# Attention in units of one head, 16 query columns and 8 rows, with the output kept in SBUF

## The diff under test

A unit is now one head, 16 query columns and 8 query rows (128 queries) over 32 key columns. There are 256 units, as there were steps. Local scores lie in up to four groups of 4 key rows by 32 columns, each against the 4 or 8 rows of queries that can see it: 384 columns, or 320 for the first and last block of rows. GpSimd copies the keys of a column block into a tile of their own, once for 16 units. The bias is added in place in PSUM, and one exponential covers local and context scores. In the value product the probabilities are the weights and 65 columns of values move, one of them ones. Four units share one reciprocal, one product, two transposes and one copy into yS. The Hyena half of y and the output weights are loaded during attention, and the band matrices are stored by GpSimd's queue in half-size pieces.

```diff
+KB_START = [0, 8, 24, 32]
+QUARTERS = [(0, 0, 4), (1, 0, 8), (2, 0, 8), (3, 4, 8)]
+def key_quarters(rb):
+    return [q for q in QUARTERS if not (rb == 0 and q[0] == 0) and not (rb == 7 and q[0] == 3)]
+TABLE_OFF = [384, 0, 0, 0, 0, 0, 0, 704]
...
-                self.m = [sb("bd_m%d" % i, [128, 8, 640], BF16, st) for i in range(2)]
-                self.ld, self.mk, self.st = S("bd_ld"), S("bd_mk"), SS("bd_st", 2)
+                self.m = [sb("bd_m%d" % i, [128, 4, 640], BF16, st) for i in range(2)]
+                self.ld, self.mk, self.st = S("bd_ld"), S("bd_mk"), SS("bd_st", 2, True)
...
-            def sp_store(self, j):
-                sp.wait_ge(*self.mk.at(8 * (j + 1)))
-                sp.dma_start(out=bandM[j], in_=self.m[j % 2][:].rearrange("x q m -> x (q m)")).then_inc(
+            def pool_store(self, j):
+                pool.wait_ge(*self.mk.at(4 * (j + 1)))
+                pool.dma_start(out=bandM[j // 2][:, (j % 2) * 2560:(j % 2 + 1) * 2560], in_=self.m[j % 2][:].rearrange("x q m -> x (q m)")).then_inc(
                     self.st[j % 2].up(16), 16)
...
+        def mixer_open(stack):
+            H["yS"] = sb("o_y", [128, KC, T], BF16, stack, "right")
+            H["wo"] = sb("o_w", [128, KC, D], BF16, stack, "right")
...
+                kx = [sb("a_kx%d" % i, [128, 64, 32], BF16, st) for i in range(3)]
+                vt = [sb("a_v%d" % i, [128, 16, 4, 130], BF16, st) for i in range(2)]
+                vC = [sb("a_vC%d" % i, [128, 2, 130], BF16, st) for i in range(2)]
+                tab = [sb("a_t%d" % i, [128, 2, 1024], F32, st) for i in range(2)]
+                PT = [sb("a_P%d" % i, [128, 640], BF16, st) for i in range(4)]
+                yq = [sb("a_yq%d" % i, [128, 2, 128], BF16, st) for i in range(2)]
+                rec = [sb("a_rec%d" % i, [128, 2, 2], F32, st) for i in range(2)]
...
+                def unit(n):
+                    return n // 64, (n // 16) % 4, (n // 2) % 8, n % 2
+                def local(rb):
+                    return sum(16 * (q1 - q0) for _, q0, q1 in key_quarters(rb))
...
+                    sp.dma_start(out=qj[b][:], in_=qT[cs, :]).then_inc(at_in[b].up(16), 16)
+                    sp.dma_start(out=kj[b][:], in_=kT[cs, :]).then_inc(at_in[b].up(16), 16)
+                    sp.dma_start(out=kcj[b][:], in_=kcT[cs, :]).then_inc(at_in[b].up(16), 16)
+                    if j < 2:
+                        sp.wait_ge(*at_one.at(4))
+                    sp.dma_start(out=vC[b][:, :, 1:129], in_=vc_d[:, cs].rearrange("(i p) c -> p i c", p=128)).then_inc(
+                        at_in[b].up(16), 16)
+                    vsrc = v_d[:, cs].rearrange("(m r x) c -> r x m c", r=4, x=64)
+                    for cb in range(4):
+                        for rr in range(4):
+                            sp.dma_start(out=vt[b][32 * rr:32 * rr + 32, :, cb, 1:129],
+                                         in_=vsrc[rr, KB_START[cb]:KB_START[cb] + 32]).then_inc(at_in[b].up(16), 16)
+                def sp_table(t):
+                    if t >= 2:
+                        sp.wait_ge(*at_e.at(16 * (t - 1)))
+                    sp.dma_start(out=tab[t % 2][:], in_=rpb_t2[t // 4, t % 4]).then_inc(at_tab[t % 2].up(16), 16)
                 def sp_prog():
                     sp_load(0)
+                    sp_table(0)
+                    sp_table(1)
+                    bands.sp_load()
                     sp_load(1)
...
+                    for kc in range(4):
+                        sp.dma_start(out=yS[:, kc, :], in_=yT[kc * 128:(kc + 1) * 128, :]).then_inc(at_y4.up(16), 16)
+                    for t in range(2, 16):
+                        sp_table(t)
+                        if t in (5, 9):
+                            sp_load(t // 4 + 1)
+                def pool_prog():
+                    for hf in range(2):
+                        pool.dma_start(out=wo[:, :, hf * 512:(hf + 1) * 512], in_=wcols(w_out, hf * 512, 512)).then_inc(
+                            at_wo.up(16), 16)
+                    for t in range(16):
+                        pool_keys(t)
+                        bands.pool_build(t)
+                        bands.pool_store(t)
+                def pool_keys(t):
+                    j, cb = t // 4, t % 4
+                    if cb == 0:
+                        pool.wait_ge(*at_in[j % 2].at(320 * (j // 2 + 1)))
+                    if t >= 3:
+                        pool.wait_ge(*at_s.at(16 * (t - 2)))
+                    kv = kj[j % 2][:].rearrange("d (r x) -> d r x", x=64)
+                    pool.tensor_copy(out=kx[t % 3][:], in_=kv[:, :, KB_START[cb]:KB_START[cb] + 32]).then_inc(
+                        at_kx.up(), 1)
...
+                def pe_scores(n):
+                    j, cb, rb, hh = unit(n)
+                    b, hp, k = j % 2, slice(64 * hh, 64 * hh + 64), 2 * (n % 3)
+                    if n % 64 == 0:
+                        pe.wait_ge(*at_in[b].at(320 * (j // 2 + 1)))
+                    if n >= 3:
+                        pe.wait_ge(*at_p.at(n - 2))
+                    t = n // 16
+                    if n % 16 == 0:
+                        pe.wait_ge(*at_kx.at(t + 1))
+                    kv = kx[t % 3][hp, :, :].rearrange("d r x -> d (r x)")
+                    qv = qj[b][hp, :].rearrange("d (r x) -> d r x", x=64)
+                    c0 = k * 512 + 512 - local(rb)
+                    for c, q0, q1 in key_quarters(rb):
+                        r4 = 8 * rb - 4 + 4 * c
+                        w = 16 * (q1 - q0)
+                        pe.matmul(psall[:, c0:c0 + w], kv[:, 32 * r4:32 * r4 + 128],
+                                  qv[:, 8 * rb + q0:8 * rb + q1, 16 * cb:16 * cb + 16], start=True, stop=True)
+                        c0 += w
+                    for i in range(2):
+                        mm = pe.matmul(psall[:, c0 + 128 * i:c0 + 128 * (i + 1)], kcj[b][hp, 128 * i:128 * (i + 1)],
+                                       qv[:, 8 * rb:8 * rb + 8, 16 * cb:16 * cb + 16], start=True, stop=True)
+                    mm.then_inc(at_s.up(), 1)
+                def pe_values(n):
+                    j, cb, rb, hh = unit(n)
+                    b, q = j % 2, n // 4
+                    pe.wait_ge(*at_p.at(n + 1))
+                    if n % 4 == 0 and q >= 2:
+                        pe.wait_ge(*at_v.at(q - 1))
+                    o0 = 130 * ((n // 2) % 2) + 65 * hh
+                    parts, c0 = [], 0
+                    for c, q0, q1 in key_quarters(rb):
+                        w = 16 * (q1 - q0)
+                        parts.append((w, c0, 16 * q0, vt[b][:, 2 * rb - 1 + c, cb, 65 * hh:65 * hh + 65]))
+                        c0 += w
+                    for i in range(2):
+                        parts.append((128, c0 + 128 * i, 0, vC[b][:, i, 65 * hh:65 * hh + 65]))
+                    parts = parts[-1:] + parts[:-1]
+                    for i, (w, p0, m0, v) in enumerate(parts):
+                        mm = pe.matmul(ps[6 + q % 2][m0:m0 + w, o0:o0 + 65], PT[n % 4][:, p0:p0 + w], v,
+                                       start=(i == 0), stop=(i == len(parts) - 1))
+                    mm.then_inc(at_o.up(), 1)
+                def pe_turn(q):
+                    pe.wait_ge(*at_y.at(q + 1))
+                    pt = ps[6 + q % 2].bitcast(BF16)
+                    for u in range(2):
+                        mm = pe.transpose(pt[:, 768 + 128 * u:896 + 128 * u], yq[q % 2][:, u, :], ident[:])
+                    mm.then_inc(at_t.up(), 1)
...
+                    for it in range(N + 7):
+                        if it < N:
+                            pe_scores(it)
+                        if 3 <= it < N + 3:
+                            pe_values(it - 3)
+                        if it % 4 == 1 and it >= 9:
+                            pe_turn((it - 9) // 4)
...
+                def dve_norm(q):
+                    o2 = ps[6 + q % 2][:, 0:260].rearrange("p (u x) -> p u x", u=2)
+                    dve.wait_ge(*at_o.at(4 * q + 4))
+                    if q >= 2:
+                        dve.wait_ge(*at_t.at(q - 1))
+                    dve.reciprocal(out=rec[q % 2][:], in_=o2[:, :, 0:130:129]).then_inc(at_r.up(), 1)
+                    dve.wait_ge(*at_r.at(q + 1))
+                    dve.tensor_tensor(out=yq[q % 2][:].rearrange("p u (h d) -> p u h d", h=2),
+                                      in0=o2[:, :, 1:129].rearrange("p u (h d) -> p u h d", h=2),
+                                      in1=rec[q % 2][:].unsqueeze(3).broadcast_to([128, 2, 2, 64]),
+                                      op=ALU.mult).then_inc(at_y.up(), 1)
+                def dve_out(q):
+                    j, cb, rq = q // 16, (q // 4) % 4, q % 4
+                    dve.wait_ge(*at_t.at(q + 1))
+                    dve.tensor_copy(
+                        out=yS[:, 4 + j, :].rearrange("p (r x) -> p r x", x=64)[:, 16 * rq:16 * rq + 16,
+                                                                               16 * cb:16 * cb + 16],
```

(121 more changed lines are left out.)

35 lines of the change are left out of this document (10 added, 25 removed).

## What the kernel has to compute

```python
win_start = np.clip(qcol - NA_WIN_COLS // 2, 0, GRID_W - NA_WIN_COLS)
kb_start = np.clip(np.arange(n_cb) * NA_QBLOCK_COLS - NA_WIN_COLS // 2, 0, GRID_W - NA_KBLOCK_COLS)
kcol = kb_start[:, None] + np.arange(NA_KBLOCK_COLS)[None, :]      # 32 key columns for 16 query columns
...
def one_row(r):
    rs = jnp.clip(r - wr // 2, 0, rows - wr)                       # first of wr = 8 key rows
    ...
    s_loc = einsum('bjqhd,brjkhd->bhjqrk', q_blk, k_blk)
    s_loc = s_loc + rpb[:, dr_idx][:, :, dc_idx]                   # relative bias
    s_loc = jnp.where(col_ok, s_loc, NEG_BIG)                      # 16 of the 32 columns remain
    s_ctx = einsum('bjqhd,bchd->bhjqc', q_blk, kc)                 # 256 context keys
    p = softmax(concatenate([s_loc, s_ctx], axis=-1))
    o = einsum(p_loc, v_blk) + einsum(p_ctx, vc)
...
y = jnp.concatenate([y_hy, y_na], axis=-1) @ w_out                 # y_hy: the long convolution, 512 channels
```

## Baseline

| | us |
|---|---|
| time, median of 3 runs | 4529.78 |
| profiled execution, its own time | 4574.44 |
| its span on the slowest core | 4573.0 |
| start of the store of the Hyena half (chain of waits) | 1451.44 |
| first and last start of the bias addition (L1453) | 1486.8 and 1903.6 |
| first product of the output projection (L1509) | 1955.9 |

### One profiled run, no edit

The page is one execution under the profiler, slowest core; times in us unless marked ns, Lnnn a source line. Parts: engine busy times, 40 slices in busy tenths (PEclk is TensorE's granted clock), DMA queues, the critical chain, the costliest instruction groups (busy, mean ns, idle before and its releaser), DMA issues.

```text
span 4573.0 us, 81951 instructions; the slowest of 8 cores (4517.1 to 4573.0 us)
## 1 busy us (share of the span) xinstructions
PE 3799.1 (83%) x26452; PEld 1870.0 (41%) x26452; DVE 2774.9 (61%) x4302; ACT 1936.6 (42%) x3520; POOL 951.3 (21%) x821
## 2 busy tenths in 40 slices
PE   4875497877542777588999999999989899999999
PEld 1111243332111666444555544444433455554444
DVE  5762685115433888668888873433367888888222
ACT  1332542112330555367655553332266765555111
POOL 0000010101006311002444430003260144444000
PEclk9997598985665999899999999999999999999888
DMA  4669665945896232374333346544376433333553
GB/s 83 201 216 325 205 93 97 152 97 176 269 321 208 87 108 76 96 224 125 66 66 70 67 109 204 178 116 88 72 154 206 125 65 65 65 65 90 183 168 127
DMA packets 425960, 629.72 MB, mean 138 GB/s; under 512 B 184926, under 2 KB 338526, under 8 KB 399269
## 3 DMA queue, kind: packets, MB, share of 16 engines
q1 hardware_dynamic: 238166, 548.84, 37.6%
q0 software_dynamic: 187376, 75.64, 14.3%
HBM read 445.74 MB, written 237.52 MB: 149 GB/s over the span
## 4 chain that ended last, share of the span: by engine, by line
PE 63%; DMA 14%; DVE 9%; issue 6%; ACT 4%; POOL 2%; SPq 1%; DVEq 0%; ACTq 0%; POOLq 0%
PE psall L1635 27%; PE psall L1724 14%; PE psall L1873 5%; PE psall L1788 3%; DVE a_E L1453 2%; PE psall L738 2%; DMA Zd<-h_Zst 2%; DMA k_Bt<-BdK 2%; PE psall L970 2%; ACT a_P L1462 2%; POOL h_y L1295 1%; ACT sq_j L404 1%; PE psall L2075 1%; PE psall L1509 1%; PE psall L652 1%
## 5 line engine op out<-in xcount | busy, mean ns | idle before, releaser
L1724 PE MATMUL psall<-f_wd,f_a 128*128 128x512 bf16 x2816 | 651.6, 396 | 0.0
L1635 PE MATMUL psall<-hnT,f_wu 128*128 128x458 bf16 x3024 | 645.5, 356 | 0.0
L1635 PE MATMUL psall<-hnT,f_wg 128*128 128x458 bf16 x3024 | 645.4, 356 | 0.0
L1619 POOL TENSOR_TENSOR f_stg<-f_sg,f_uc 128x456 bf16<-128x456 f32 (+1 forms) x396 | 457.1, 1154 | 685.2 <-DVE f_uc L1676 670.8
L1670 DVE SCALAR_TENSOR_TENSOR f_t<-psall,f_fw,f_t 128x456 f32<-128x456 f32 (+1 forms) x792 | 544.5, 688 | 40.1 <-ACT f_t L1658 15.7
L1658 ACT ACTIVATE f_t<-psall,f_fb,f_fw 128x456 f32<-128x456 f32 (+1 forms) x792 | 536.9, 718 | 22.8 <-PE psall L1635 20.0
L560 DVE SCALAR_TENSOR_TENSOR ru_t<-psall,sq_s,ru_gg 128x1024 f32<-128x1024 f32 x128 | 164.1, 1282 | 530.3 <-ACT sq_s L414 508.5
L1648 ACT ACTIVATE f_sg<-f_gc 128x456 f32<-128x456 f32 (+1 forms) x396 | 230.6, 582 | 482.5 <-DVE f_gc L1676 444.1
L1724 PEld LDWEIGHTS psall<-f_wd,f_a 128*128 128x128 bf16 x2816 | 283.6, 101 | 355.6 <-issue 128.3
L1635 PEld LDWEIGHTS psall<-hnT,f_wg 128*128 128x128 bf16 x3024 | 293.9, 97 | 289.6
L1635 PEld LDWEIGHTS psall<-hnT,f_wu 128*128 128x128 bf16 x3024 | 293.9, 97 | 289.6
(11 more groups left out here) (185 smaller groups left out, 5741.8 us busy)
## 6 DMA issues: line engine op xcount, KB each, us to landing
hbuf<-ru_o SPq DMA_DIRECT2D x96, 512.0 KB, 3.9
ru_h<-hbuf SPq DMA_DIRECT2D x96, 512.0 KB, 5.0
actT<-f_stg SPq DMA_DIRECT2D x42, 1024.0 KB, 4.8
f_a<-actT SPq DMA_DIRECT2D x14, 2816.0 KB, 11.9
BdK<-f_stg SPq DMA_DIRECT2D x64, 512.0 KB, 2.9
k_Bt<-BdK SPq DMA_DIRECT2D x16, 2048.0 KB, 22.9
cd_w<-w_mod POOLq DMA_DIRECT2D x40, 512.0 KB, 12.7
KKd<-k_st SPq DMA_DIRECT2D x16, 1024.0 KB, 15.9
```

Source lines behind the costliest of these rows:

```text
L1619: pool.tensor_tensor(out=stg[j % 2][:, s:s + m], in0=sg[i % 3][:, 0:m], in1=uc[i % 3][:, 0:m], op=ALU.mult).then_inc(fu_a.up(), 1)
L1635: mm = pe.matmul(ps[n % 7][:, 0:m + 2], w[:, kc, :], hnT[:, kc, s:s + m + 2], start=(kc == 0), stop=(kc == KC - 1))
L1724: mm = pe.matmul(ps[4 + 2 * (it % 2) + hf], aS[sl % 2][:, j, sub * 128:(sub + 1) * 128], wd[:, j, hf * 512:(hf + 1) * 512], start=(j == 0) ...
```

## Expected

VectorE was taken to bound attention, before and after the change. The stage's -176 us, the end's -46 and the start's +25 summed to -197 us, giving 4333 us, range 4285 to 4410.

## Measured

Change in run time: +1.5%.

| | us |
|---|---|
| before, undisturbed runs | 4529 to 4530 |
| after, undisturbed runs | 4592 to 4603 |
| ratio after / before | 1.0151, 95% interval 1.0121 to 1.0181 |
| predicted | 4333 (4285 to 4410) |

The change made the kernel 1.5% slower, about 68 us. Beside the experiments the kernel before was timed again, at 4533 to 4549 us, and their ratios are to these times.

The account below looks back on a forecast made before the run.

Parts of the forecast that it names:

- 0.94 was predicted: Attention unit: VectorE's 0.90 us, plus a little for coupling through three score buffers and bursts, taken as 0.94 us.
- VectorE bounds ... TensorE, at a clock of 0.94, is not the limit: Attention before the change: VectorE's operations take 1465 ns of a 1.63 us step; TensorE does not limit.
- a little: Attention stage: cost allowed for VectorE's bursts of 1.1 us, coupled with ScalarE through three score buffers.
- the stage would keep 0.94: Attention stage: TensorE's clock, 0.94 before the change, with half clock considered only in the slow case.
- VectorE's and ScalarE's operations: Attention units: bias about 540 ns, reciprocal about 180, product and copy 425 each; ScalarE's exponential about 0.75 us.
- The preload at the end: After attention: yT store, output weight load and load of y move under attention, 46 us less.
- the way in: Start of attention: ones fills, the cast load of output weights and the first key copy add 25 us.
- a key copy: GpSimd in attention: 4 us for a key copy of 2048 columns, at 2 ns a column.
- the 241 predicted: Attention stage: 241 us at 0.94 us a unit, 176 us less than before.
- The other side: Attention: half clock and weight loads give 1.7 us units, first loads cost 60 us, total near 4560; slower 0.02.

## Review

### Why the prediction was wrong

**The main cause.** The kernel was predicted 197 us faster and came out 1.5% (about 70 us) slower, because TensorE, and not VectorE, sets the time of the new attention stage. It does so for three reasons that add up: it is granted 1.2 GHz throughout (0.50, where the old stage had 0.94), it stops for 1.6 us in every four units, and it changes the shape of its products six times a unit (the old step changed it twice in 36 products). A unit takes 1.94 us, where 0.94 was predicted and the old step took 1.61; the stage takes 496 us instead of 412.

**The failed step** is "VectorE bounds ... TensorE, at a clock of 0.94, is not the limit", read from the old stage and carried over to the new, where VectorE's 0.90 us became a unit of 0.94. TensorE's own time in the new unit was never summed. By the traces taken since it is: about 1000 moved columns (columns of the operand that streams through the array) at 1.2 GHz, 0.83 us; six changes of shape at 0.11 to 0.15 us over the 0.05 of an unchanged one, some 0.75 us; and a quarter of the 1.6 us stop, 0.4 us. Together 1.98 us, against the measured 1.94.

**The stop.** The prediction allowed "a little" for VectorE's bursts through the three score buffers. The dependence that costs is another: a value product waits for the copy that frees its output bank, and VectorE reaches it only behind the bias of the newest scores. Moving the copy one unit earlier, and nothing else, brought the kernel from about 4598 to 4503 us, 0.8% under the kernel before as timed beside it, and the stage from 496 to 400 us.

**The changes of shape.** All times here are with the copy earlier. With all value products 128 wide, which takes four of a unit's six changes away and alters the output, the kernel took 4417 us against 4503, and a unit with all its products 1.09 us against 1.59, so 0.13 us a change. With all of them 64 wide, ten in place of six, and the output that of the reference, it took 4426 us; part of that gain is that the two halves overlapped, ten starts within 0.32 us. Both say that the change between widths costs, and not the narrow width. The Trainium skill, "TensorEngine Tiling (Array Packing)", Key Properties, states that changing the tiling mode, and not just the tile, drains TensorE. The trace agrees: the starts of value products are 0.05 us apart within a shape, 0.16 to 0.20 us where it changes.

**The clock.** That the stage would keep 0.94 was an assumption. With the copy earlier and full-width value products, the half height of the score products (64 of the array's 128 rows) is shown to hold the clock down. Running the same score products through all 128 rows raised it from 0.50 to 0.84 and above and brought 4417 to 4369 us; no product was added, but the last two changes of shape went too. Two further kernels kept those two changes and added nearly the same number of moved columns. Twenty more full-height products a unit (1300 columns) raised the clock to 0.91, and the kernel was then faster (4475 us) than with eight more (4506 us, clock 0.50). Issuing the half-height score products three times (1280 columns more) left it at 0.50, with TensorE busy for 100% of the time (4647 us). So neither the number of products or columns alone nor the changes of shape alone explain the clock; the height of the products fits all of these runs. The old stage had half-height score products too, 12 of its 36 products a step, beside 24 of full height, and was granted 0.94. The Trainium skill, "TensorE: Matmul & The Clock Gate", in What's actually happening, has the clock set by how busy TensorE has been recently; as a busy share of the profile that does not hold in these runs, where 100% stayed at 0.50 and 67% had 0.84, and the measurement decides. It was not tried whether full-height scores alone, with the mixed widths of the value products left in, would raise it; so how the clock's part divides between height and changes of shape in the kernel as changed stays open.

**What held.** VectorE's and ScalarE's operations came out as sized or below: the bias 550 ns on average against 540, reciprocal 173 against 180, product 425 against 425, copy 282 against 425; the exponential about 690 against 750. VectorE was busy for 185 us of 497, 0.72 us a unit without the gaps between its operations, so it was not the limit. The preload at the end was worth 41 us against 46, and the way in cost 28 against 25: two fills of 7.0 us ahead of the value loads, sixteen of these loads in 18 us of issuing, and a key copy of 1.9 us (4 had been set). With the copy earlier, value products of full width and score products of full height, which takes out the stop, all changes of shape and most of the low clock, the stage took 262.5 us, near the 241 predicted; the output of that kernel is not that of the reference.

**The other side** was named, half clock and dear weight loads, but at 1.7 us a unit and with a chance of 2% for slower. Its time of 4560 us was nearer than the forecast, in part by luck: its unit was too short (1.7 against 1.94 us, some 60 us over 256 units) and its start too dear (60 us against 28). The price of the half clock could have been had from the old stage's own rows: TensorE was already busy for 316 of 417 us there at the high clock, so a stage that feeds it less evenly had to be priced at both levels.

### What to carry to other kernels

Before an engine is named as the limit of a rewritten stage, sum every engine's time in it, TensorE's at both of its clocks and with each change between product shapes as an item of its own. Keep products of one shape together (here all first halves and then all second halves, which also overlapped, saved 77 us over mixed widths), and place the operation that frees a bank ahead of the newest work on its engine's queue. A stage of half-height products may run at 1.2 GHz even when TensorE never idles, so more rows a product can be worth more than fewer columns.

### What the runs showed of the hardware

- A change between weight shapes (128*128 and 128*64, 65 moved columns) put 0.16 to 0.20 us between starts where 0.05 us stood within a shape, at 1.2 GHz.
- Added work shortened the stage: with twenty in place of eight extra products a unit it fell from 399 to 377 us, since the clock went from 0.50 to 0.91.
- TensorE was busy for 100 us of 100 and still granted 0.50 when most of its columns moved through 64 rows; through 128 rows it had 0.84 with 66.7 us of 100 busy.
- Products with 64-wide weights that wrote different halves of the PSUM rows overlapped: ten of them started within 0.32 us at 1.2 GHz, and a unit took 1.13 us (median) where six products of mixed width made it 1.59.
